# Expert retrieval on Trainium2: each choice of the gathered half, made in one piece, is cut into seven parts that follow seven successive pairs of rows

**Profiler page.** How to read it: one execution, slowest core, us unless ns; L and a number is a source line. 1 busy time by engine, 2 the same in 40 slices (tenths; PEclk the granted TensorE clock), 3 DMA queues, 4 the chain that set the end, 5 groups by cost and what they waited for, 6 DMA issues and landing times. The chain is left out here.

```text
span 3792.7 us, 42327 instructions
## 1 busy us (share of the span) xinstructions
PE 3098.6 (82%) x14243; PEld 2039.9 (54%) x14243; DVE 2631.8 (69%) x4877; ACT 689.3 (18%) x1717; POOL 1225.0 (32%) x951
## 2 busy tenths in 40 slices
PE   7959887887699988998748977788498977977974
PEld 3424774876466555565313454677465654655641
DVE  4786762896677768677775164587677777777687
ACT  1102001144111111111111142124211111111111
POOL 2521000193333334333332010057333433433443
PEclk8979898998899999999869999898799999989987
DMA  6526013023999999999978301303599999999997
GB/s 232 175 70 222 5 46 113 1 100 127 398 402 385 409 381 385 409 379 388 387 297 332 136 2 45 113 23 150 231 401 410 383 383 383 411 380 384 410 380 292
DMA packets 273378, 1000.96 MB, mean 264 GB/s; under 512 B 19886, under 2 KB 87144, under 8 KB 205344
## 3 DMA queue, kind: packets, MB, share of 16 engines
q0 software_dynamic: 78112, 553.68, 36.0%
q1 hardware_dynamic: 132672, 413.41, 28.4%
q10 hardware_dynamic: 62400, 31.46, 2.8%
HBM read 962.80 MB, written 35.68 MB: 263 GB/s over the span
## 5 line engine op out<-in xcount | busy, mean ns | idle before, releaser
L2053 POOL DMA_INDIRECT pages<-in_uv,pages x512 | 816.0, 1594 | 1365.1 <-DVEq L2083 1233.0
L2391 PE MATMUL banks<-h_chan,u_ring 128*128 128x256 f32 x4096 | 961.9, 389 | 210.8 <-ACT h_tok L2262 109.2
L2391 PEld LDWEIGHTS banks<-h_chan,u_ring 128*128 128x128 f32 x4096 | 790.9, 195 | 444.2 <-issue 246.3
L2092 DVE CUSTOM_DVE_ANT_0 pages<-pages,h_tok 128x1024 f32<-128x1024 f32 x512 | 615.5, 1220 | 283.6 <-DMA pages<-in_uv,pages 281.5
L2081 DVE SCALAR_TENSOR_TENSOR gain_row<-pages,gain_row 128x1024 f32<-128x1024 f32 x508 | 652.4, 1284 | 61.0 <-issue 0.5
L2419 PE MATMUL banks<-mod_rows,h_chan 128*128 128x512 f32 x1024 | 473.4, 607 | 43.1 <-DVE h_chan L1923 43.1
L2419 PE MATMUL banks<-mod_rows,h_tok 128*128 128x512 f32 x1024 | 470.1, 603 | 46.1 <-DVE h_tok L1923 46.1
L2039 POOL TENSOR_SCALAR mod_rows<-c_rows,mod_rows 128x128 f32<-128x128 f32 x320 | 281.3, 897 | 286.4 <-ACTq L2229 212.4
L2419 PEld LDWEIGHTS banks<-mod_rows,h_chan 128*128 128x128 f32 x1024 | 198.0, 194 | 252.5 <-issue 246.7
L2419 PEld LDWEIGHTS banks<-mod_rows,h_tok 128*128 128x128 f32 x1024 | 197.2, 193 | 250.6 <-issue 244.7
L2244 ACT ACTIVATE pages<-pages 128x2 f32<-128x2 f32 x256 | 52.0, 203 | 1378.1 <-DVEq L2094 1377.6
(11 more groups left out here) (302 smaller groups left out, 2805.1 us busy)
## 6 DMA issues: line engine op xcount, KB each, us to landing
u_ring<-in_uT SPq DMA_DIRECT2D x256, 512.0 KB, 14.6
mod_rows<-in_uv SPq DMA_DIRECT2D x256, 512.0 KB, 14.8
pages<-in_ada_w SPq DMA_DIRECT2D x16, 2048.0 KB, 7.9
gate_grid<-pages SPq DMA_DIRECT2D x16, 2048.0 KB, 6.3
pages<-in_diff_w_qkv SPq DMA_DIRECT2D x12, 2048.0 KB, 15.9
pages<-in_peer_w_q SPq DMA_DIRECT2D x8, 2048.0 KB, 14.0
mod_rows<-gate_grid ACTq DMA_DIRECT2D x30, 512.0 KB, 33.8
cond<-gate_grid ACTq DMA_DIRECT2D x30, 512.0 KB, 34.4
```

The source lines that it names most:

```text
L2053: pool.indirect_dma_start(core.page(page_of[slot]), None, uv_tab, bass.IndirectOffsetOnAxis(ap=experts[:, at:at + 1], axis=0))\
L2092: dve.tensor_tensor_reduce(out=row_u, in0=row_u, in1=core.h[:, GATHERED[slot // SLOTS], :], scale=1.0, scalar=0.0, op0=ALU.mult, op1=ALU.a ...
L2391: last = pe.matmul(core.psum[:, 4 + i % G_RING, 0:DT], u_tiles[:, i % U_RING, d, :], core.hT[:, d, DENSE_TOKENS], start=(d == 0), stop=(d ...
```

**Old kernel.**

| | us |
|---|---|
| median of three runs | 3802.54 (3797.02 to 3807.08) |
| the profiled execution | 3794.54 |
| its span, first to last instruction | 3792.7 |
| VectorE busy | 2631.8 (69%) |
| TensorE busy (matmul) | 3098.6 (82%) |
| ScalarE busy | 689.3 (18%) |
| GpSimd busy | 1225.0 (32%) |
| DMA: 1000.96 MB in all, mean | 264 GB/s over the span |
| gathers, 512 of them, by POOL | 553.68 MB |

**Computes.**

```python
q = (hb @ w_q).reshape(128, 8, 2, 128)                 # 8 heads, two sides
s = jnp.einsum('thpc,pnc->thpn', q, subkeys)           # 128 keys a side
s1, i1 = lax.top_k(s[:, :, 0], 16)
s2, i2 = lax.top_k(s[:, :, 1], 16)
cand = (s1[..., :, None] + s2[..., None, :]).reshape(128, 8, 256)
top_s, top_i = lax.top_k(cand, 16)
e = i1[top_i // 16] * 128 + i2[top_i % 16]              # 16384 experts
gate = softmax(top_s)
act = gelu(einsum('thkd,td->thk', u_tab[e], hb)) * gate
return einsum('thk,thkd->td', act, v_tab[e])
```

**Patch.**

`choose` is cut into functions (`best_sides`, `candidates`, `best_pairs`, `below_best`, `decode`, `name_experts`); for the dense half, and for the first choice of the gathered half, it calls them all in the old order, on all rows. The seven choices in the loop call `choose_part` instead, one part behind each of seven successive pairs, with `settle` two pairs behind the last and ScalarE's Exp one pair behind it. The parts of `top16` over the four sides are two, each on half of the rows; so are those over the two heads.

```diff
+FIRST_PART, CHOICE_PARTS = 3, 7
...
+    def best_sides(k, first, last):
+
         b, quarter = k // QUARTERS, k % QUARTERS
         scored = scores[:, b, quarter * COLS:(quarter + 1) * COLS]
-        top16(dve, rows_of(scored, rows), rows_of(work, rows), rows_of(best, rows), rows_of(where, rows))
+        views = [rows_of(ap, rows)[first:last] for ap in (scored, work, best, where)]
+        top16(dve, *views)
...
+    def best_pairs(first, last):
+
+        views = [rows_of(ap, heads)[first:last] for ap in (cand, work, top, top_at)]
+        top16(dve, *views)
...
+    def choose_part(k, part):
+
+        if part < 2:
+            best_sides(k, part * rows // 2, (part + 1) * rows // 2)
+        if part == 2:
+            candidates()
+            best_pairs(0, heads // 2)
+        if part == 3:
+            best_pairs(heads // 2, heads)
+            below_best(k)
+        if part == 4 or part == 5:
+            decode(k, part - 4)
+        if part == 6:
+            name_experts(k)
...
             def due(p):                                  # VectorE
 
-                k = p // CHOICE_PAIRS + 1
-                if p % CHOICE_PAIRS == CHOICE_PAIRS // 2 and k < len(GATHERED) * QUARTERS:
-                    choose(first_choice + k)
-                    settle(first_choice + k)
+                k, step = p // CHOICE_PAIRS + 1, p % CHOICE_PAIRS
+                if k < len(GATHERED) * QUARTERS:
+                    if FIRST_PART <= step < FIRST_PART + CHOICE_PARTS:
+                        choose_part(first_choice + k, step - FIRST_PART)
+                    if step == FIRST_PART + CHOICE_PARTS + 1:
+                        settle(first_choice + k)
...
             def due(p):                                  # ScalarE
 
-                k = p // CHOICE_PAIRS + 1
-                if p % CHOICE_PAIRS == CHOICE_PAIRS // 2 and k < len(GATHERED) * QUARTERS:
+                k, step = p // CHOICE_PAIRS + 1, p % CHOICE_PAIRS
+                if k < len(GATHERED) * QUARTERS and step == FIRST_PART + CHOICE_PARTS:
                     exps(first_choice + k)
```

More of the change, by code:

```diff
@@ L1737, in by_head, with candidates @@
         return ap.rearrange("p (h s) -> p h s", h=heads)
-    def choose(k, between=None):
+    def best_sides(k, first, last):
         b, quarter = k // QUARTERS, k % QUARTERS
-        own = slice(k * slots, (k + 1) * slots)
         scored = scores[:, b, quarter * COLS:(quarter + 1) * COLS]
-        top16(dve, rows_of(scored, rows), rows_of(work, rows), rows_of(best, rows), rows_of(where, rows))
+        views = [rows_of(ap, rows)[first:last] for ap in (scored, work, best, where)]
+        top16(dve, *views)
+    def candidates():
         sides = best.rearrange("p (h m i) -> p h m i", h=heads, m=2)
@@ L1751, in choose, with below_best, decode @@
         dve.drain()
-        if between is not None:
-            between()
-        top16(dve, rows_of(cand, heads), rows_of(work, heads), rows_of(top, heads), rows_of(top_at, heads))
+    def best_pairs(first, last):
+        views = [rows_of(ap, heads)[first:last] for ap in (cand, work, top, top_at)]
+        top16(dve, *views)
+    def below_best(k):
+        own = slice(k * slots, (k + 1) * slots)
         dve.tensor_tensor(by_head(gates[:, own]), by_head(top),
                           by_head(top)[:, :, 0:1].broadcast_to([P, heads, TOPK]), ALU.subtract)
+    def decode(k, m):
@@ L1758, in choose @@
         keys = wheref.rearrange("p (h m i) -> p h m i", h=heads, m=2)
[L1759 to L1775, removed]
@@ L1776, in choose @@
-        if b in GATHERED:
+        into = picked if k // QUARTERS in GATHERED else (firsts(k), seconds(k))
+        if m == 0:
+            dve.tensor_scalar(digit, top_at, 4, None, ALU.logical_shift_right)
+        else:
+            dve.tensor_scalar(digit, top_at, TOPK - 1, None, ALU.bitwise_and)
+        dve.drain()
+        dve.tensor_copy(digitf, digit)
+        dve.drain()
+        dve.tensor_tensor(hot, over(digitf, [P, slots, TOPK], 2), over(iota16, [P, slots, TOPK], 1),
+                          ALU.is_equal)
@@ L1777, in choose, with name_experts @@
+        dve.drain()
+        hot4 = hot.rearrange("p (h s) i -> p h s i", h=heads)
+        dve.tensor_tensor(hot4, hot4, over(keys[:, :, m, :], [P, heads, TOPK, TOPK], 2), ALU.mult)
+        dve.drain()
+        dve.tensor_reduce(into[m], hot, AX.X, ALU.add)
+        dve.drain()
+    def name_experts(k):
+        own = slice(k * slots, (k + 1) * slots)
+        if k // QUARTERS in GATHERED:
             dve.scalar_tensor_tensor(picked[0], picked[0], float(KEYS), picked[1], ALU.mult, ALU.add)
@@ L1781, in choose @@
         dve.drain().then_inc(chosen, 1)
+    def choose(k, between=None):
+        best_sides(k, 0, rows)
+        candidates()
+        if between is not None:
+            between()
+        best_pairs(0, heads)
+        below_best(k)
+        decode(k, 0)
+        decode(k, 1)
+        name_experts(k)
[3 more added lines that the diff above has]
+        if part == 2:
+            candidates()
+            best_pairs(0, heads // 2)
+        if part == 3:
+            best_pairs(heads // 2, heads)
+            below_best(k)
+        if part == 4 or part == 5:
+            decode(k, part - 4)
+        if part == 6:
+            name_experts(k)
     def normalise(k):
@@ L1791, in normalise @@
         return dve.drain()
-    return choose, normalise, iota16
+    return choose, choose_part, normalise, iota16
 def choice_order():
@@ L2058, in _ @@
         def _(dve):
-            choose, normalise, iota16 = selection(core, l, dve, chosen, dense_keys(first_keys), dense_keys(second_keys))
+            choose, choose_part, normalise, iota16 = selection(core, l, dve, chosen, dense_keys(first_keys), dense_keys(second_keys))
             def settle(k):
```

**After the run.** The kernel now needs 1.5% less time.

The changed kernel takes 3745.8 us (median of four runs, 3741.99 to 3747.05) against 3804.8 (four runs, 3797.02 to 3807.23): a ratio of 0.9847, 95% interval 0.983 to 0.9864. Beside later runs it was 3747.4 against 3804.5, 0.9851 (0.983 to 0.9872). It is faster by 57 to 59 us, where 80 were forecast. Its profiled execution took 3742.0 us, with a span of 3740.2.

A forecast was written before the change was run, and what follows sets the result against it. DMA engines were taken to bound both loops, empty only at choices: 33.1 + 9 + 39.6 = 81.7 us regained, rounded to 80, so 3794.5 becomes 3714.5 profiled, 3722 us as forecast median; range 3706 to 3765.

The forecast's parts named there:

- the likeliest case: The forecast of 3722 us itself, nearly all empty DMA time in both loops regained: 3708 to 3738 us, chance 0.74.
- DMA bounds both loops, and what counts is its empty time: Both loops over pairs: DMA engines full at 410 and 411 GB/s between choices, so only time with nothing to move counts.
- The stop of VectorE makes the dip, through gathers, gates and ScalarE's wait: At each choice VectorE stops 18.0 us; no page is freed, ScalarE stands 17.63 us, and DMA runs empty.
- A reserve of some 17 us, so stops below it cost nothing: Behind a choice's start, transfers already asked for keep DMA busy some 17 us, against a stop of 18.
- The parts' durations: Pairs with a part behind them in the loops: six long ones of 8.1 to 9.0 us, 51.3 in sum.
- I take 0: VectorE falling 2.8 us behind per second-layer choice, 0.3 in the first: costed at 0, upper bound 22 us.
- 84.0 us of dips as the largest gain, 81.7 of it taken: Empty DMA time in 14 choices, 33.1 + 11.3 + 39.6 us; taken as gained 33.1 + 9 + 39.6, rounded down to 80.
- The last choice of the first layer, 9 of 11.3 us: Choice 7 of the first layer, near the end of the u tiles: 9 us gained, bounds 3 and 11.3.
- The first layer's gain is passed on: End of first layer: time saved moves all behind it; the rival that it isn't gave 3763 us, chance 0.06.
- ScalarE's long wait: ScalarE's wait of 17.63 us for `chosen` ahead of the Exp, at a choice: forecast to be gone.
- dips half filled: Rival: with a smaller reserve a shorter dip stays at each choice, gaining 42 us: 3760 us, chance 0.12.
- The way that the rival had weighed: POOL's gather issues held for a part of up to 3.3 us: two take 10.4 us a pair, 14 in six.

The follow-up runs named there:

- The floor: Changed kernel with the work of the 14 choices in the loops left out, experts and gates copied from the first choice: 3731.8 us, ratio 0.9809.
- the second trace of before: The unchanged kernel before, run once more for another trace: first gather at 963.9 us, projection behind the first layer 98.9 us.

**Why the prediction came out right in its direction and too high in its size.**

It said 3722 with a range of 3706 to 3765, and the time was 3745.8; by itself the likeliest case had a range up to 3738, which the time missed. Going by its steps:

- *DMA bounds both loops, and what counts is its empty time.* Held. The rate between choices is unchanged (409 and 410 against 410 and 411), and with the work left out it is 409 and 410 throughout.
- *The stop of VectorE makes the dip, through gathers, gates and ScalarE's wait.* Held; ScalarE's share by itself is 15 us of 57 to 59.
- *A reserve of some 17 us, so stops below it cost nothing.* Held in the second layer for the lengths that were tried: with stops of 9 us or less (two, three, seven and twelve parts) it runs at 408 or 409. In the first it held only in part: 402 to 407. Lengths between 9 and 18 us were not tried, so the 17 itself stays an estimate.
- *The parts' durations: 8.6, 9.0, 8.1, 8.5, 8.5 for the pairs of steps 4 to 8.* Measured 8.7, 9.1, 8.3, 8.8, 8.8; a lag of 1.0 us more in five pairs, at the one choice shown.
- *"I take 0" for that lag, with a bound of 22 us.* This is the first mis-sized term. The floor shows what the work behind the pairs costs in all: 7.6 us in the first loop and 4.7 in the second, 12 together, inside the bound but not 0.
- *84.0 us of dips as the largest gain, 81.7 of it taken.* This is the second. Work left out gives 72: the term was too large by 10. The formula took the rate outside of dips as fixed, but the last 100 us of the second loop fell from 413 to 384 (381 in the floor), which is 100 x 29/410 = 7 us given back. That accounts for the second loop, where the floor gained 34.2 of 39.6. In the first it gained 38.2 of 44.4; 2 of these 6 us are its rate of 409 over the long stretch, the rest isn't accounted for.
- *The last choice of the first layer, 9 of 11.3 us.* The window over it went from 307 to 384 GB/s, an empty time of 45 x 26/410 = 2.9 us where 11.3 was: 8.4 gained. (The parts of this choice begin ahead of the window, so it's a little less.)
- *The first layer's gain is passed on.* Held within the traces' scatter: the projection takes as long as in the second trace of before.
- *Signs:* the spacing of choices in the second layer was forecast at about 129 us and is 129.5 (3557.84 - 2910.28 over five), TensorE's clock stays at 1.00 in both long stretches, ScalarE's long wait is gone. Some missed narrowly. The first stretch has 406 where 408 was asked for; one window of 5 us in it fell to 244 GB/s at 1705, 2.0 us of empty time. POOL's longest wait, said to be under 15, is 15.6, at a wait for gates. TensorE's clock is 0.89 in the window over the first layer's last choice, where it was 0.75 before.

As an estimate from these rows, the 84.0 us less what is left of them in the changed kernel, 753 x 4/410 = 7.3, 2.9 and 830 x 2/410 = 4.0, and less the 7 at the end, is 63, where 57 to 59 were measured.

Of the rivals, "dips half filled" (3760 us) came nearer than the forecast: 14 us away against 24. Its mechanism isn't what happened: no shortened dip stays at each choice of the second layer, whose first 530 us run at 410. TensorE's clock did not fall in the long stretches. What stays open: by which wait the work behind the pairs turns into empty DMA time (the waits for gates aren't it), and why the end of the second loop moves its bytes at 384 GB/s.

**What to carry to other kernels.**

Where the transfers are the bound, a pause of the engine that frees their buffers costs little as long as it is well inside what is queued: here pieces of 9 us cost next to nothing in the second layer, and one of 18 us cost 6. Cut it so far, and no further: three, seven and twelve pieces brought no clear gain over two. Price such a change by leaving the work out, before summing the dips: the sum of empty times was 84 us, the gain without the work 72, and 7 us of the difference came back at the end of a loop, where the same bytes then moved more slowly. One trace is a sample: two stretches that the edit didn't touch differed by 4 and 9 us between two traces of the same kernel.

**What the runs showed of the hardware.**

Some short copies and conversions of VectorE last longer beside a gather's issue on POOL. In the changed kernel, all of line 1776 (a cast of 32 elements) and of line 1793, min/median/max ns; they were 180/181/505 and 180/181/181 in the kernel before, where POOL stood idle during the choices in the loops (the longer casts there are in the dense half's choices, beside other work of POOL):

```profile
L1776 DVE CAST pages<-pages x64: 180/363/435, 681.5 to 3549.3; 128x32 f32<-128x32 uint32 x64
L1793 DVE TENSOR_SCALAR pages<-pages x16: 181/416/418, 962.4 to 3558.1; 128x32 uint32<-128x32 f32 x16
```

The two issues beside the part whose cast is shown above, at 3540.54:

```profile
3539.05 1.92 POOL L2094 DMA_INDIRECT pages<-in_uv,pages  x1 [5.12 <-DVEq L2124]
3541.27 1.28 POOL L2094 DMA_INDIRECT pages<-in_uv,pages  x1 [0.30 <-issue]
```

The cast ends at 3540.97, and so does the first issue. This is so each time: all 41 of these instructions that took over 0.4 us (27 casts, 14 of line 1793) lie beside such a first issue of 1.92 us and end within 0.01 us of its end. So VectorE waits here for POOL, some 0.25 us each time. POOL doesn't wait: the first issue is as long as in the kernel before, the second one of 1.28 us lies between the 0.94 and the 1.44 that it takes in the kernel before, and all 512 together take 786.7 us instead of 816.0. Not every short instruction waits: the shift of 32 elements at 3540.28 lies beside the same issue and took 0.18 us.

The Trainium skill, page "SBUF — State Buffer", section "Who interferes with whom", has VectorE in a two-port mode and GpSimd lock each other out, the later of the two for the whole instruction of the other. The trace agrees on VectorE's side, for these casts and conversions. The way that the rival had weighed, issues held up for as long as a part, doesn't show.

The transfers of u and v tiles, 14.6 and 14.8 us from issue to landing in the median before, take 19.4 and 19.8 in the changed kernel, with the same bytes. The gathers don't take longer (16.4 before, 15.3 now), nor do the gates' loads (33.8 and 34.4, now 33.2 and 34.2). So only the tiles' queue waits longer when there are no dips, and the loops are shorter all the same.
